# The order of six head units in a hybrid attention layer: forgetting, stick-breaking, banded

## The edit

The list of units has another order: FOX 1 moves from place 3 to place 1, and STICK 0 and 1 from places 1 and 2 to places 2 and 3. All else that depends on a unit's kind (weights in DRAM, normalisation, banks, buffers) follows from the list. Nearly every number of AT moves too, and seven names are added, each for one unit (from "span_2" on); the diff below has the first lines of AT and the last ones of after.

```diff
-UNIT = [(FOX, 0), (STICK, 0), (STICK, 1), (FOX, 1), (BAND, 0), (BAND, 1)]
+UNIT = [(FOX, 0), (FOX, 1), (STICK, 0), (STICK, 1), (BAND, 0), (BAND, 1)]
...
-AT = {"p0": 0.483, "pk": 0.5, "kv1": 3.824, "kv1b": 0.186, "wom": 0.149, "womk": 0.373, "bl": 0.09, "vl": 0.348,
-      "vlk": 0.026, "wor": 0.64, "work": 0.304, "wolo": -0.327, "wolo_m": 0.021, "wolo_r": 0.032, "rw0": 3.553,
-      "xk": 0.342, "x1": 2.352, "x1k": 0.239, "rs0": 2.746, "rs1": 4.576, "k1": 4.229, "kvev": 0.868, "knorm": 0.036,
-      "kturn_stick": 0.35, "kturn": 0.032, "qg": 0.848, "qgw": 1.627, "kvw": 1.394, "qg0": 4.917, "qg0k": 0.369,
-      "qev": -1.362, "qturn": -0.466, "fturn": 0.253, "decay": 0.317, "decay_sum": 0.326, "first": 0.807,
-      "first_0": 1.339, "span": 1.75, "span_0": 1.466, "span_3": 1.095, "span_4": 0.846, "lag": 0.838, "half": 0.566,
+AT = {"p0": 0.399, "pk": 0.404, "kv1": 3.836, "kv1b": 0.188, "wom": 0.21, "womk": 0.428, "bl": 0.046, "vl": 0.383,
+      "vlk": 0.041, "wor": 0.641, "work": 0.304, "wolo": -0.954, "wolo_m": 0.033, "wolo_r": 0.022, "rw0": 3.491,
+      "xk": 0.3, "x1": 2.302, "x1k": 0.261, "rs0": 2.714, "rs1": 4.59, "k1": 4.229, "kvev": 0.341, "knorm": 0.029,
+      "kturn_stick": 1.418, "kturn": 0.935, "qg": 1.128, "qgw": 2.012, "kvw": 1.522, "qg0": 4.7, "qg0k": 0.368,
+      "qev": -1.065, "qturn": -0.211, "fturn": 0.154, "decay": 0.264, "decay_sum": 0.157, "first": 0.807,
+      "first_0": 1.373, "span": 1.772, "span_0": 1.381, "span_3": 1.02, "span_4": 0.827, "lag": 1.2, "half": 0.529,
...
+      "knorm_5": 0.035, "span_2": 1.528, "recip_1": 0.201, "kturn_1": 0.795, "values_3": 0.454,
+      "kturn_stick_3": 0.423, "knorm_1": -0.03, "weigh_3": 0.217}
```

More of the change, by code:

```diff
@@ L76, in width @@
     return P * len(blocks(n // HU))
-AT = {"p0": 0.483, "pk": 0.5, "kv1": 3.824, "kv1b": 0.186, "wom": 0.149, "womk": 0.373, "bl": 0.09, "vl": 0.348,
-      "vlk": 0.026, "wor": 0.64, "work": 0.304, "wolo": -0.327, "wolo_m": 0.021, "wolo_r": 0.032, "rw0": 3.553,
-      "xk": 0.342, "x1": 2.352, "x1k": 0.239, "rs0": 2.746, "rs1": 4.576, "k1": 4.229, "kvev": 0.868, "knorm": 0.036,
-      "kturn_stick": 0.35, "kturn": 0.032, "qg": 0.848, "qgw": 1.627, "kvw": 1.394, "qg0": 4.917, "qg0k": 0.369,
-      "qev": -1.362, "qturn": -0.466, "fturn": 0.253, "decay": 0.317, "decay_sum": 0.326, "first": 0.807,
-      "first_0": 1.339, "span": 1.75, "span_0": 1.466, "span_3": 1.095, "span_4": 0.846, "lag": 0.838, "half": 0.566,
-      "values": 0.325, "recip": 0.827, "weigh": 0.229, "vsplit": -0.208, "gfin": -0.497, "gturn": 0.518,
[19 rows of a table removed]
+AT = {"p0": 0.399, "pk": 0.404, "kv1": 3.836, "kv1b": 0.188, "wom": 0.21, "womk": 0.428, "bl": 0.046, "vl": 0.383,
[4 more added lines that the diff above has]
+      "first_0": 1.373, "span": 1.772, "span_0": 1.381, "span_3": 1.02, "span_4": 0.827, "lag": 1.2, "half": 0.529,
+      "values": 0.206, "recip": 0.666, "weigh": 0.665, "vsplit": 0.254, "gfin": -1.197, "gturn": 0.15,
[20 rows of a table added]
 def plan():
```

## The computation

```python
def hybrid_layer(x, norm_g, w_in, b_forget, q_norm_ch, k_norm_ch, q_norm_fox, k_norm_fox, rel_bias, w_out):
    h = rmsnorm(x, norm_g)
    proj = jnp.einsum('bsd,dp->bsp', h, w_in)
    (q_sb, k_sb, v_sb, g_sb, q_ch, k_ch, v_ch, g_ch, q_fx, k_fx, v_fx, g_fx, f_logit) = jnp.split(...)
    o_sb = stick_breaking_attention(...)      # w = exp(log_sigmoid(z) + reversed sum of log_sigmoid(-z)), no norm
    o_ch = chunked_relpos_attention(...)      # softmax over 9 chunks of 64 keys, bias, q and k normalised
    log_f = jax.nn.log_sigmoid(f_logit + b_forget)
    o_fx = forgetting_attention(...)          # softmax with summed log_f as bias, q and k normalised
    mixed = jnp.concatenate([merge_heads(o_sb) * jax.nn.silu(g_sb), merge_heads(o_ch) * jax.nn.silu(g_ch),
                             merge_heads(o_fx) * jax.nn.silu(g_fx)], axis=-1)
    return x + jnp.einsum('bsm,md->bsd', mixed, w_out)
```

## The kernel as it stood

| What | us |
|---|---|
| median of 3 runs | 424.41 |
| the runs | 421.86, 424.41, 424.59 |
| span of the profiled execution, slowest core (7) | 422.1 |
| spans of the 8 cores | 419.3 to 422.1 |
| TensorE matmul busy | 382.7 (91%) |
| VectorE busy | 278.8 (66%) |
| ScalarE busy | 260.0 (62%) |
| GpSimd busy | 151.2 (36%) |

### One profiled run, no edit

The page is one execution under the profiler, slowest core; times in us unless marked ns, Lnnn a source line. Parts: engine busy times, 40 slices in busy tenths (PEclk is TensorE's granted clock), DMA queues, the critical chain, the costliest instruction groups (busy, mean ns, idle before and its releaser), DMA issues.

```text
span 422.1 us, 5986 instructions; the slowest of 8 cores (419.3 to 422.1 us)
## 1 busy us (share of the span) xinstructions
PE 382.7 (91%) x1996; PEld 314.2 (74%) x1996; DVE 278.8 (66%) x507; ACT 260.0 (62%) x508; POOL 151.2 (36%) x166
## 2 busy tenths in 40 slices
PE   6949799979999999999998999999999699986974
PEld 4949799758887877887876878777788577765762
DVE  3964645965555657767475578696668867678773
ACT  4865756955445776456474646676656966784661
POOL 3658832500010022132114244334223446394342
PEclk9977899989999999999999999999999999998998
DMA  7983042923231351100182011057435546448601
GB/s 198 260 227 92 3 105 75 221 63 119 76 86 24 104 163 43 33 26 26 33 189 78 26 50 25 27 135 215 99 101 140 139 134 155 107 123 184 202 17 50
DMA packets 22622, 44.01 MB, mean 104 GB/s; under 512 B 2736, under 2 KB 2736, under 8 KB 22592
## 3 DMA queue, kind: packets, MB, share of 16 engines
q1 hardware_dynamic: 22352, 43.62, 39.6%
q10 hardware_dynamic: 144, 0.00, 0.0%
q0 software_dynamic: 96, 0.01, 0.0%
HBM read 43.07 MB, written 0.56 MB: 103 GB/s over the span
## 4 chain that ended last, share of the span: by engine, by line
PE 53%; DVE 17%; ACT 10%; issue 7%; DMA 6%; POOL 5%; SPq 0%; ACTq 0%; DVEq 0%; POOLq 0%
PE ps L1139 26%; PE ps L1156 5%; PE ps L1195 4%; PE ps L1133 4%; PE ps L1137 3%; PE ps L1204 3%; PE ps L1217 3%; DMA rb<-decay_scratch 2%; DVE wkv L903 2%; DVE kst L955 2%; DVE rb L1027 2%; DMA wraw<-w_kv 2%; POOL z L695 2%; DMA rawkv<-xT 2%; PE ps L1235 2%
## 5 line engine op out<-in xcount | busy, mean ns | idle before, releaser
L1139 PE MATMUL ps<-wkv,xs 128*128 128x512 f32 x816 | 215.4, 401 | 0.0
L1139 PEld LDWEIGHTS ps<-wkv,xs 128*128 128x128 f32 x816 | 147.4, 189 | 28.9
L1133 PE MATMUL ps<-wkv,xs 128*128 128x264 f32 x192 | 52.1, 307 | 3.8 <-ACT wkv L746 2.0
L660 POOL TENSOR_TENSOR kmr<-kms,mhalf 128x4 f32<-128x4 f32 x26 | 30.0, 1154 | 58.7 <-DVE kms L925 58.3
L1137 PE MATMUL ps<-wkv,xs 128*128 128x256 f32 x192 | 50.3, 294 | 0.0
L903 DVE TENSOR_TENSOR wqg<-wraw,wqg 128x512 fp32r<-128x512 f32 x48 | 40.2, 838 | 9.8 <-ACT wqg L746 9.1
L1156 PE MATMUL ps<-wqg,xs 128*128 128x512 f32 x144 | 42.2, 402 | 1.9 <-DVE wqg L903 1.9
L1133 PEld LDWEIGHTS ps<-wkv,xs 128*128 128x128 f32 x192 | 39.0, 203 | 6.4 <-issue 3.5
L903 DVE TENSOR_TENSOR wkv<-wraw,wkv 128x512 fp32r<-128x512 f32 (+1 forms) x52 | 38.5, 764 | 6.0 <-ACT wkv L746 5.9
L746 ACT ACTIVATE wkv<-wraw 128x512 fp32r<-128x512 f32 (+1 forms) x66 | 39.5, 628 | 3.4 <-DMA wraw<-w_kv 3.1
L807 ACT ACTIVATE kst<-ps,gain 64x256 fp32r<-64x256 f32 x52 | 24.3, 468 | 26.1 <-PE ps L1167 25.7
(11 more groups left out here) (128 smaller groups left out, 576.6 us busy)
## 6 DMA issues: line engine op xcount, KB each, us to landing
wraw<-w_qg SPq DMA_DIRECT2D x48, 256.0 KB, 4.7
wraw<-w_kv SPq DMA_DIRECT2D x40, 256.0 KB, 2.8
wraw<-w_o SPq DMA_DIRECT2D x24, 256.0 KB, 3.5
rawkv<-xT SPq DMA_DIRECT2D x16, 256.0 KB, 5.5
rb<-decay_scratch SPq DMA_DIRECT2D x8, 512.0 KB, 5.0
wraw<-w_kv SPq DMA_DIRECT2D x8, 260.0 KB, 6.5
rb<-band_bias SPq DMA_DIRECT2D x5, 320.0 KB, 5.2
rawkv<-band_bias SPq DMA_DIRECT2D x3, 320.0 KB, 8.0
```

Source lines behind the costliest of these rows:

```text
L660: nc.gpsimd.tensor_tensor(kmr[:, i % 4, :], kms[:, :], mhalf[:, 0:HU], ALU.pow).then_inc(s_kmr, 1)
L1133: nc.tensor.matmul(ps[:, at, 0:UW + HG], xk, wkv[:, k, w, 0:UW + HG], **flags)
L1139: ins = nc.tensor.matmul(ps[:, at, :], xk, wkv[:, k, w, 0:2 * UW], **flags)
```

## On the chip

Change in run time: -1.0%.

The kernel takes 419.65 us (median of 6 runs) where the kernel before takes 424.49 in the same comparison (6 runs); the ratio is 0.9896 with a 95% interval of [0.9865, 0.9928], so 3.1 to 5.7 us were won.

A forecast was written before the change was run, and what follows sets the result against it. After the start TensorE was taken to bound the kernel, with only its idle time movable by the order. The sum was 424.4 - 3 + 2 - 0.5 = about 423 us, in a range of 416 to 428.5.

The forecast's parts named there:

- About 3 us come back where a forgetting unit's keys met the stick-breaking heads: Second stick-breaking unit, now separated from a forgetting unit's keys: about 3 us of TensorE waiting expected back.
- Because POOL's normalisation queues with the 2.36 us weigh: Reason given for the 3 us: on POOL, normalising a forgetting unit's keys queues with the weigh of 2.36 us.
- The waits that the forecast named: TensorE waits in the whole run: four for normalised keys cost 1.9 us, three for weighed z cost 1.9 us.
- Stick-breaking heads beside the banded units cost about 2 us: Banded projections, formerly beside forgetting heads: banded keys need POOL too, so 2 us more waiting expected.
- 3.7 us of idle time: TensorE's idle time from 300 to 340 us, taken as that of the stretch where stick-breaking heads join the banded projections.
- 5.2 us of VectorE and 8.3 of POOL: Work added beside the banded projections by four stick-breaking heads in place of forgetting ones.
- The strongest way to the other side: Stick chain does not fit in the shorter unit: four heads cost 1.5 us more each, kernel about 429 us.
- tail and start work on the same units as before: Start and tail keep their units, so only about 12 us can be won, between 100 and 380 us.
- 0.5 us at the start: Start of the kernel: the new step times may trim 0.5 us.
- The forecast's bound of 12 us: Between 100 and 380 us, TensorE's idle time leaves only about 12 us to win.

## Looking back

### Why the prediction was right in its direction and half of its mechanism, and too small

The forecast was 423 us in a range of 416 to 428.5, with 0.47 for within 1% and 0.31 for faster by over 1%. The measured time is 419.65 us, 1.04% faster, with both classes inside the interval.

Cut both executions where the projection of each of the six units starts, and call the stretches stages, 0 to 5; beside the projection of a unit the four heads of the unit before it go through attention. The main cause of the 4.8 us is the idle time of TensorE in stage 3, where a unit of eight blocks is projected beside four stick-breaking heads: 3.67 us before, with a forgetting unit projected, and 0.38 after, with a stick-breaking unit; that stage is 3.96 us shorter (median over the cores). Of this 1.29 us go back in stage 4, where the first banded unit is projected, and 0.66 in stage 1; 0.77 more are won in stage 2. The four stages together are 2.8 us shorter. The second part is stage 5, in which the second banded unit is projected, 1.97 us shorter, with its idle time at 3.19 instead of 5.82 us; it comes without the new order.

- "About 3 us come back where a forgetting unit's keys met the stick-breaking heads": right in place and size. Before, four such heads beside a stick-breaking unit, one stage earlier, left only 1.25 us idle. With the new order and the old times stage 3 fell to 65.9 us and 1.30 us idle; with the new times of the three moved units as well, to 64.3 and 0.38. So the order gives 2.4 us of idle time there and the new times 0.9 more.
- "Because POOL's normalisation queues with the 2.36 us weigh" (the product on GpSimd): a quarter of it. The waits that the forecast named were taken from the whole run, 1.9 + 1.9 us; in this stage they are 1.6 us for the weighed product and 0.2 us for normalised keys, so that 3 us came out is in part luck. In the kernel before, with POOL's part of the norm cut, the idle time fell by 0.8 us only; with the norm cut on all three engines by 1.25. Moving two weight splits to other places, with nothing left out, gave 0.6 us, and both together 2.05. The other 1.24 of the 3.29 us that went away was not taken apart; it may lie in VectorE's lighter work on keys without a norm, in the spacing of the heads (1.75 block times before, 1.53 after) or in further places of steps.
- Stick-breaking heads beside the banded units cost about 2 us: measured 1.29 us longer, 0.65 us of it idle time. The direction was right and the size near, the grounds less so. The forecast gave that stretch 3.7 us of idle time, read from 300 to 340 us; but stage 4 has 0.49 us, and most of the 3.7 lies in the stage behind it. It added 5.2 us of VectorE and 8.3 of POOL; on core 0 the stage has 3.9 and 1.0 us more, as other work of POOL moved out of it.
- The strongest way to the other side, that the stick chain does not fit in the short unit, is real. With the new order and the old times (only the spacing of four heads changed) stage 4 had 11.5 us of idle time and the kernel took 443.1 us. The new times avoid it.
- The step that failed: "tail and start work on the same units as before", and the sum has nothing for the stage of the second banded unit, whose pair of units is also the same, nor for the new step times but 0.5 us at the start. The old order with the new times of the start, of unit 0 and of the banded units took 0.9943 of the time before, with an interval of 0.9902 to 0.9983, about 2.4 us, and its stage 5 was 49.4 us where it was 51.2. The forecast's bound of 12 us did hold the idle time of 340 to 380 us, but no term of the sum touched it; the same work in another order waited less. The gain at the start cannot be told from the spread: that stage lasted 66.6 to 68.5 us among kernels with the same start.

Order and times are not two gains that add. The old order with all new times took 1.2% longer than before, with 9.0 us of idle time in the stage that was meant to gain, though part of that may be the narrow head spacing that came along. The new order with the new times of the moved units alone took 2.9% longer, since stage 1 grew to 78.4 us and stage 4 to 52.3. Of the parts that were tried, only the new times of the ends won anything alone; the new order is a gain only with all the new times. Whether times could be found for the old order that empty its fourth stage too was not tried, so it is not shown that the new order is better than the old one with times fitted as well.

How an operation's place alone can cost is seen in the kernel before: a weight split on VectorE that takes 0.69 us elsewhere started 0.43 us after POOL's weigh, took 2.49 us and ended 0.55 us after it. With the split put one step later it took 0.80 us and the transposes behind it stopped waiting; the kernel's time did not change measurably (0.9984, 0.9959 to 1.0008, with one more split moved). The Trainium skill, SBUF — State Buffer, section "SBUF: two separate sides", says that a VectorE operation with two SBUF inputs, against a GpSimd operation that reads SBUF, and that GpSimd operation lock one shared pair of ports: the one that starts first has it for its whole length. The trace agrees: the split (two SBUF inputs) waited to the weigh's end, while the low part of the keys (one input in PSUM) ran its usual 0.48 us beside it.

### What to carry to other kernels

Where one sorted list of times orders all engines, a new order of the work and the times are one change: judge it stage by stage, with the stages cut at the same work, and expect the new order with only a part of its times to be slower. Idle time in a stage whose work does not change is not fixed, and belongs in the range of the forecast. Where a long operation of one helper engine holds up one of another, as the 2.4 us weigh did a split of 0.69 us, put what TensorE waits for ahead of the one that will be held.

### What the runs showed of the hardware that was not expected

- The blocking goes both ways. With the new order and the old times, while the first banded unit was projected, POOL's product on the keys (0.61 us elsewhere) took 2.29 us when it started 0.21 us after VectorE's scan of 2.08 us; right after, VectorE's split of 0.69 us took 2.48 us beside a weigh of 2.44 us.
- In all of the kernel before, VectorE's splits of the query and gate weights took 838 ns in the mean and after 691 ns, on the slowest core of each, with the same shape and count (48): 7.1 us less busy time of VectorE (40.2 to 33.1) with no operation changed. Other operations took longer instead, such as the 16 splits of x at the start (1105 to 1260 ns on core 7), so VectorE's whole busy time on core 7 fell by 2.4 us only (278.8 to 276.4).
- Leaving the norm of a forgetting unit's keys out on POOL took 9.2 us of its work out of stage 3 (24.6 to 15.4 us on core 0) and changed that stage's length by 1.0 us in the median and the kernel's time not measurably (0.9996, 0.9964 to 1.0028).
